# A hybrid decoder layer on eight cores: the sample's attention output in a pass of its own behind the gates, cache pages spread over the gates, modulation tiles in other stages, constants in one transfer

## Chip, cores and metric

One Trainium2 chip, all 8 cores, one launch. Core c works on half of the blocks of prompt c // 2 and on sample c. The metric is device time in microseconds (us) of the slowest core; smaller is better.

## What is computed

One layer, D_MODEL 2048, 16 heads of 128, for 4 prompts of 2048 tokens and 8 samples of one token, each sample with 16384 cached positions in pages of 128:

```
mod = silu(c) @ w_mod + b_mod            # shift1, scale1, gate1, shift2, scale2, gate2; 12288 columns
h = RMSNorm(x) * (1 + scale1) + shift1
q, k, v, B, C, h_conv, gate_A, gate_B = split(h @ w_in)
o_A = stick_breaking_attention(q, k, v)  # strictly causal; the sample attends to its pages
o_B = B * causal_conv3(C * h_conv)
merged = sigmoid(gate_A) * (o_A @ w_attn_out) + sigmoid(gate_B) * (o_B @ w_conv_out)
x = x + gate1 * (merged @ w_out)
h = RMSNorm(x) * (1 + scale2) + shift2
x = x + gate2 * SwiGLU(h)                # d_ff 5632
y = RMSNorm(x)
```

Outputs are y, the new k and v, and the last rows of the convolution's input.

## The kernel before

Each core holds its 1024 prompt tokens and its sample's token as columns 0 to 1023 and 1024 (NS) of transposed activations: features on the 128 partitions, 16 feature blocks (KC), 1025 columns (TOK). A product of 128 output features is a helper, `single`: for each of the three column groups G3 (342, 342, 341) it takes a PSUM bank and runs 16 accumulating matmuls. Each of the five engines runs a program written out by hand (`pe_prog`, `act_prog`, `dve_prog`, `pool_prog`, `sp_prog`); semaphores tie them. `tick(key)` marks an instruction, `at(key)` is what a waiter waits for.

**Weights.** `weight_tiles()` lists every weight tile in order of use, with its slot. A tile is 2048 x 256 float32 in HBM, cast to bf16 on its way (1 MB in SBUF); a `w_co` tile is half of that. There are five slots of 8 KB per partition (rings of 3 or 4 while attention uses the rest). `pool_prog` issues the loads on the queue of GpSimd (POOL), and a tile is loaded when the one before it in its slot has been used (`done_with`, recorded in `released`, in the order of TensorE's program). The cache pages (0.5 MB each in SBUF, 128 for K and 128 for V) are indirect transfers on the same queue; there are six page buffers (NPG), and page i + 6 is loaded when page i has been used.

**Order of the stages on TensorE.**
1. `mod(t)` for the first 16 of 48 `w_mod` tiles (32 matmuls of 2 columns each), ring of five banks. After the sixth, `stat` sums the squares of the own tokens over partitions; the mods behind it stand behind it in the program.
2. q: 16 heads, eight `w_q` tiles, ring of four slots, ring of eight banks. Meanwhile VectorE (DVE) squares the other core's tokens (`x_oth`, in two halves) and scales them, ScalarE (ACT) modulates them into `hTo`.
3. k and v of heads 0 and 1, then attention: 384 steps, with k, v, the first 27 of 72 convolution products and one sample operation for every second step in between. Of `sample_ops()` an op ("K", c, i) or ("V", c, i) uses one page (16 matmuls of 128 columns, or 4 of 512); "carry" and "turn" belong to a chunk of 16 pages.
4. `tail`: the remaining 45 convolution products, with the remaining 68 sample operations spread over 39 of them. Then DVE copies bank 7 to `oacc`, TensorE does `os`, and DVE writes the sample's output into column NS of `oT`.
5. The gates: for each c of 16: gate_A, `w_ao` on `oT`, gate_B, `w_co`; `mod(16 + c // 2)` when c is odd.
6. `mix`: for each c, `w_out` on `mergedT`, `mod(24 + c)`, and `stat` of block c - 1. The residual on DVE needs `x_own`, loaded a second time on SyncE's queue (SP) in four parts once the last gate products are done. Then mods 40 to 47, the second norm, and the feed-forward network (FFN) in two halves of 22 `w_fi` and 16 `w_fo` tiles.
7. The last norm and 16 blocks of y, written by SP.

The inverse root of each norm: DVE scales and adds EPS (`var`), ACT takes the root (`root`), DVE the reciprocal (`inv`). `sp_prog` loads 18 small constants one after another, transposing most by 4-byte elements, before `x_own`; ACT and DVE wait for all of them.

Of the kernel before, what the change touches and what calls it, by code (L numbers as in the profile page):

```python
# [14 lines left out]
D = 2048  # L15
KC = 16
# [15 lines left out]
G3 = [(0, 342), (342, 342), (684, 341)]  # L32
H3 = [(0, 347), (347, 347), (694, 347)]
NSLOT = 5
NPG = 6
# [25 lines left out]
def weight_tiles():  # L61
# [100 lines left out]
def attention_plan():  # L162
# [34 lines left out]
    rest = conv[27:]  # L197
    tail = []
    left = sops[so:]
    for i, (key, n, ns) in enumerate(rest):  # L200
        a, b = i * len(left) // (len(rest) - 6), (i + 1) * len(left) // (len(rest) - 6)
        tail.append((left[a:b], key))
    return steps, plan, tail


def build_core_program(nc, T, known):
    with ExitStack() as st:
# [28 lines left out]
        ones_f, ones_b = const([128], F32), const([128], BF16)  # L236
        ident_b, tri_b, cmp_b, mask_b = (const([128], BF16) for _ in range(4))
        m_all, m_before, sel = const([128], F32), const([128], F32), const([4, 4], F32)
        flag, bsb, bias_s = const([1], F32), const([16], F32), const([1], F32)
        gm2, gf2, gfin = const([16, 2], F32), const([16, 2], F32), const([16], F32)  # L240
        bm2, cw, stc = const([96, 2], F32), const([8, 3], F32), const([8, 2], F32)
        modT, A1, A2 = const([96, 2], F32), const([16, 2], F32), const([16, 2], F32)
# [4 lines left out]
        htmp, ncar, cum, stmp = const([16], F32), const([1], F32), const([1], F32), const([8], F32)  # L247
# [6 lines left out]
        cT, ptb = mem(QO0, [16, 2], F32), mem(QO0 + 128, [128], I32)  # L254
# [50 lines left out]
        steps, plan, tail = attention_plan()  # L305
# [39 lines left out]
        def pe_prog(e):  # L345
# [52 lines left out]
            def stat(tag, k, sq, sbanks, groups):  # L398

                for n, (n0, nw) in enumerate(groups):  # L400
                    if k == 0:
                        claim(sbanks[n])
                    ins = e.matmul(banks[sbanks[n]][:, 0:nw], lhsT=ones_b, rhs=sq[:, n0:n0 + nw], start=(k == 0), stop=(k == KC - 1))
                ins.then_inc(s_pe.h, s_pe.tick("stat", tag, k))
                for n, b in enumerate(sbanks):
                    freed[b] = (s_dve, ("var", tag))
# [14 lines left out]
            for c in range(H):  # L421
# [3 lines left out]
                if c % 2:  # L425
                    done_with("w_q", c // 2)
                if c in (7, 9):
                    hb = 0 if c == 7 else 1
                    b = bank(("statq", hb))
                    for k in range(KC):  # L430
                        e.wait_ge(s_dve.h, s_dve.at("sqq", hb, k))
                        ins = e.matmul(bk(b), lhsT=ones_b, rhs=hTo[:, k, hb * 512:(hb + 1) * 512], start=(k == 0), stop=(k == KC - 1))
                    ins.then_inc(s_pe.h, s_pe.tick("statq", hb))
                    freed[b] = (s_dve, ("varq", hb))
# [161 lines left out]
            for ops, key in tail:  # L596
                for op in ops:
                    sample(op)
                fill(key, 0, KC)
            e.wait_ge(s_dve.h, s_dve.at("oacc"))  # L600
# [6 lines left out]

            for c in range(KC):
                wv = weights("w_g", c)
                single(wv, 0, KC, hT, G3, ("ga", c), s_act)  # L610
                if c % 2 == 0:
                    wa = weights("w_ao", c // 2)
                if c == 0:
                    e.wait_ge(s_dve.h, s_dve.at("os"))
                single(wa, c % 2, KC, oT, G3, ("ao", c), s_dve)
                if c % 2:
                    done_with("w_ao", c // 2)
                single(wv, 1, KC, hT, G3, ("gb", c), s_act)
                done_with("w_g", c)
                if c % 2 == 0:  # L620
                    wc = weights("w_co", c // 2)
                if c == 0:
                    e.wait_ge(s_dve.h, s_dve.at("cb", 7, 2))
                single(wc, c % 2, 8, oconvT, G3, ("co", c), s_dve)
                if c % 2:
                    done_with("w_co", c // 2)
# [750 lines left out]
```

## Time and profile before

| | |
|---|---|
| median of 3 runs | 3164.42 us (3158.8 to 3269.04) |
| the profiled execution | 3170.8 us; span of the slowest core (0) 3169.3 us, of the others 3147.3 to 3166.2 |
| TensorE busy | 2756.5 us (87%), mean granted clock 0.95 |
| DVE, ACT, GpSimd busy | 817.9, 844.8, 357.7 us |
| DMA | 383.47 MB written at a mean of 121 GB/s; POOL's queue 64.2% of the 16 engines' span, SP's 6.8% |
| chain that ended last | TensorE 79%, DMA 12%, SP's queue 2%, DVE 2% |

The stretches in the rows below follow the stages; a stage's own limit is read from its row, not from the averages. Matmul durations in the profile overlap (310 ns each for 342 columns, issued every 146 ns), so starts are compared, not durations summed. The granted clock is a share of 2.4 GHz, 0.5 being 1.2 GHz.

### The profile page before, as it was taken

What the parts mean: (1) busy time and instruction counts of PE and PEld (TensorE: products, weight loads), DVE (VectorE), ACT (ScalarE), POOL (GpSimd) and SP (SyncE); (2) the same over time, 40 slices, a digit from 0 to 9 for tenths busy, and PEclk for the clock granted to TensorE, in tenths of its full rate; (3) what the DMA queues carried; (4) which work ended last, traced back from release to release, by engine and by line L of the source; (5) the groups of instructions that cost most, each with busy time, mean ns of one, the idle gap of its engine ahead of it and who ended that gap; (6) DMA issues with size and microseconds to landing.
All of it is one profiled execution on the core that took longest, in us unless ns stands there. A gap on an engine that the chain in (4) does not pass through costs nothing.

```text
span 3169.3 us, 55201 instructions; the slowest of 8 cores (3147.3 to 3169.3 us)
## 1 busy us (share of the span) xinstructions
PE 2756.5 (87%) x21142; PEld 1802.8 (57%) x21142; DVE 817.9 (26%) x1604; ACT 844.8 (27%) x1617; POOL 357.7 (11%) x482
## 2 busy tenths in 40 slices
PE   0259999999999999776799998886999999999992
PEld 0136766666566565443466665554666666666661
DVE  0036234444444444311121111123111111111114
ACT  0234166666666665200011110112100000100010
POOL 1000012222222221232000000000000000000000
PEclk9779999999999999888899999897999999999996
DMA  6896579989999998999865647998433344433335
GB/s 55 194 198 131 107 127 153 158 147 153 153 148 156 154 153 138 152 171 173 72 97 97 103 80 136 208 174 154 80 69 70 65 80 92 78 69 68 66 55 106
DMA packets 137102, 383.47 MB, mean 121 GB/s; under 512 B 57864, under 2 KB 66192, under 8 KB 116368
## 3 DMA queue, kind: packets, MB, share of 16 engines
q0 software_dynamic: 65664, 329.28, 64.2%
q1 hardware_dynamic: 71184, 50.65, 6.8%
q8 instruction: 178, 2.92, 0.4%
q14 instruction: 76, 0.62, 0.1%
HBM read 683.94 MB, written 25.21 MB: 224 GB/s over the span
## 4 chain that ended last, share of the span: by engine, by line
PE 79%; DMA 12%; SPq 2%; DVE 2%; issue 1%; ACT 1%; another core or an unknown queue 1%; POOL 0%; ACTq 0%; DVEq 0%; POOLq 0%
PE bank L393 47%; PE bank L460 8%; PE bank L453 7%; DMA arena<-cache_v,arena 4%; PE bank L493 3%; PE bank L468 3%; DMA arena<-w_mod 3%; SPq L1210 2%; PE bank L574 2%; PE bank L585 2%; PE bank L547 2%; DMA arena<-cache_k,arena 2%; DMA arena<-x_own 2%; PE bank L571 2%; PE bank L526 1%
## 5 line engine op out<-in xcount | busy, mean ns | idle before, releaser
L393 PE MATMUL bank<-arena 128*128 128x342 bf16 (+1 forms) x10560 | 1560.3, 310 | 31.3 <-DVE arena L1069 10.0
L393 PEld LDWEIGHTS bank<-arena 128*128 128x128 bf16 x10560 | 1029.6, 98 | 554.4 <-issue 32.8
L460 PE MATMUL bank<-arena 128*128 128x256 bf16 (+1 forms) x2176 | 297.7, 273 | 5.2 <-DVE arena L932 3.7
L1026 DVE TENSOR_TENSOR arena<-arena 128x512 bf16<-128x512 f32 (+3 forms) x384 | 212.7, 555 | 304.7 <-ACT arena L765 269.9
L453 PE MATMUL bank<-arena 128*128 128x512 bf16 (+2 forms) x1280 | 275.3, 337 | 6.9 <-DVE arena L916 3.3
L765 ACT ACTIVATE arena<-bank 128x512 bf16<-128x512 f32 (+3 forms) x384 | 188.0, 490 | 270.2 <-PE bank L574 155.3
L818 ACT ACTIVATE arena<-bank 128x342 f32<-128x342 f32 x132 | 60.2, 456 | 699.5 <-PE bank L393 699.5
L460 PEld LDWEIGHTS bank<-arena 128*128 128x128 bf16 (+1 forms) x2176 | 199.4, 97 | 75.0 <-issue 22.5
L750 ACT ACTIVATE arena<-bank,arena 128x512 f32<-128x512 f32 (+3 forms) x384 | 220.9, 575 | 20.0 <-DVE arena L1026 16.1
L468 PE MATMUL bank<-arena 128*128 128x347 bf16 (+2 forms) x1152 | 214.5, 336 | 4.8 <-ACT arena L742 3.8
L1104 DVE TENSOR_TENSOR arena<-bank,arena 128x342 bf16<-128x342 f32 x132 | 68.1, 516 | 553.9 <-PE bank L393 553.9
L755 ACT ACTIVATE arena<-arena 128x512 bf16<-128x512 f32 (+3 forms) x384 | 200.8, 523 | 36.9 <-ACT arena L750 2.2
L382 PE MATMUL bank<-arena 128*128 128x2 bf16 x1536 | 45.3, 164 | 188.6 <-ACT arena L681 85.7
L1069 DVE SCALAR_TENSOR_TENSOR arena<-bank,arena 128x342 f32<-128x342 f32 x144 | 82.4, 573 | 373.7 <-PE bank L393 349.5
L1140 POOL DMA_INDIRECT arena<-cache_k,arena x128 | 121.3, 948 | 448.3 <-PE bank L493 235.8
L453 PEld LDWEIGHTS bank<-arena 128*128 128x128 bf16 x1280 | 114.8, 98 | 97.9 <-issue 18.0
L1140 POOL DMA_INDIRECT arena<-cache_v,arena x128 | 123.6, 965 | 383.6 <-PE bank L526 210.7
L493 PE MATMUL bank<-arena 128*32 128x128 bf16 x2048 | 139.8, 222 | 27.6 <-DMA arena<-cache_k,arena 27.5
L468 PEld LDWEIGHTS bank<-arena 128*128 128x128 bf16 x1152 | 114.4, 105 | 84.3 <-issue 17.3
L382 PEld LDWEIGHTS bank<-arena 128*128 128x128 bf16 x1536 | 44.4, 100 | 193.2 <-issue 191.2
L493 PEld LDWEIGHTS bank<-arena 128*32 128x32 bf16 x2048 | 117.6, 98 | 63.5 <-issue 63.2
L585 PE MATMUL bank<-arena 128*128 128x512 bf16 (+3 forms) x384 | 125.4, 327 | 6.8 <-DVE arena L1026 6.5
(119 smaller groups left out, 1512.1 us busy)
## 6 DMA issues: line engine op xcount, KB each, us to landing
arena<-w_mod POOLq DMA_DIRECT2D x48, 1024.0 KB, 21.3
arena<-w_fi POOLq DMA_DIRECT2D x44, 1024.0 KB, 9.5
arena<-w_fo POOLq DMA_DIRECT2D x32, 704.0 KB, 7.1
arena<-x_own SPq DMA_DIRECT2D x8, 2050.0 KB, 57.9
arena<-w_g POOLq DMA_DIRECT2D x16, 1024.0 KB
k_own<-arena SPq DMA_DIRECT2D x16, 512.5 KB
y_own<-arena SPq DMA_DIRECT2D x16, 512.5 KB, 14.3
arena<-w_q POOLq DMA_DIRECT2D x8, 1024.0 KB, 17.6
```

The costliest lines, as they stand in the source:

```text
L382: ins = e.matmul(banks[b][:, 2 * c:2 * c + 2], lhsT=wv[:, k, c * 128:(c + 1) * 128], rhs=scT[:, k, :], start=(k == 0), stop=(k == KC - 1))
L393: ins = e.matmul(banks[b][:, 0:nw], lhsT=wv[:, k, col * 128:(col + 1) * 128], rhs=src[:, k, n0:n0 + nw], start=(k == 0), stop=(k == nk - 1))
L453: ins = e.matmul(banks[b][:, 0:nw], lhsT=wv[:, k, (h % 2) * 128:(h % 2 + 1) * 128], rhs=src[:, k, n0:n0 + nw], start=(k == 0), stop=(k == ...
L460: ins = e.matmul(banks[b][0:tn, 0:256], lhsT=src[:, k, t0:t0 + tn], rhs=wv[:, k, :], start=(k == 0), stop=(k == KC - 1))
L468: ins = e.matmul(banks[b][:, 0:nw], lhsT=wv[:, k, col * 128:(col + 1) * 128], rhs=hT[:, k, n0:n0 + nw], start=(k == 0), stop=(k == KC - 1))
L493: ins = e.matmul(banks[6][32 * j:32 * j + 32, m * 128:(m + 1) * 128], lhsT=qblk[:, h, :], rhs=page[pg % NPG][:, h * 128:(h + 1) * 128], st ...
L585: e.matmul(banks[3][:, c0:512], lhsT=vv[(h // 2) % 2][:, kb, (h % 2) * 128:(h % 2 + 1) * 128], rhs=Wb[(t - 3) % 3][:, c0:512], start=first ...
L750: e.activation(out=Eb[t % 3][:, c0:512], in_=banks[t % 2][:, c0:512], func=AF.Exp, bias=bsb[:, h:h + 1], scale=1.0).then_inc(s_act.h, s_ac ...
L755: e.activation(out=LKb[t % 3][:, c0:512], in_=Eb[t % 3][:, c0:512], func=AF.Ln, bias=1.0, scale=1.0).then_inc(s_act.h, s_act.tick("LK", t))
L765: e.activation(out=XSb[(t - 1) % 2][:, c0:512], in_=banks[2][:, c0:512], func=AF.Exp, scale=-1.0).then_inc(s_act.h, s_act.tick("XS", t - 1))
L1026: e.tensor_tensor(out=Wb[(t - 1) % 3][:, c0:512], in0=Eb[(t - 1) % 3][:, c0:512], in1=XSb[(t - 1) % 2][:, c0:512], op=ALU.mult).then_inc(s ...
L1140: e.indirect_dma_start(out=page[i % NPG], out_offset=None, in_=src, in_offset=bass.IndirectOffsetOnAxis(ap=pidx[:, s:s + 1], axis=0)).then ...
```

## The change

- **Constants.** The small constants are packed on the host into one tensor [128, 363] and loaded by one transfer, followed by the page table, then `x_own`. The first four `w_mod` tiles are issued by POOL ahead of its memsets.
- **Norms.** `stat` multiplies by 1/2048 (`mean_b`), and ACT does ln(x + EPS) and exp(-0.5 ln) on the banks; `var` and `inv` on DVE are gone.
- **w_mod.** Tiles 16 to 23 go to the q stage, one behind every second head; 24 to 39 to the gates, one behind every c; 40 to 47 to the first half of the FFN.
- **Sample operations.** In the tail one stands ahead of every third product (15 in all); the other 53 are spread over the first 60 of 64 places in the gates (four for each c).
- **The sample's attention output.** `w_ao` on `oT` leaves column NS out (G3P: 342, 342, 340). Behind the gates `oacc` and `os` are done, then the eight `w_ao` tiles are loaded once more (`w_ao_s`) for 16 x 16 matmuls of one column each; DVE merges column NS, for which it kept the two gate factors. `mix` waits for that.

```diff
@@ weight_tiles
     for i in range(8):
         add("w_q", i, 16, 256, four)
+        add("w_mod", 16 + i, 16, 256, four)
...
             add("w_co", c // 2, 8, 256, five)
-        if c % 2:
-            add("w_mod", 16 + c // 2, 16, 256, five)
-    for c in range(16):
-        if c % 2 == 0:
-            add("w_o", c // 2, 16, 256, five)
         add("w_mod", 24 + c, 16, 256, five)
     for i in range(8):
-        add("w_mod", 40 + i, 16, 256, five)
+        add("w_ao_s", i, 16, 256, five)
+    for i in range(8):
+        add("w_o", i, 16, 256, five)
...
+            if half == 0 and j < 16 and j % 2:
+                add("w_mod", 40 + j // 2, 16, 256, five)
@@ attention_plan
+    tail = [([left.pop(0)] if i % 3 == 0 else [], key) for i, (key, n, ns) in enumerate(rest)]
+    places = 16 * 4 - 4
+    gate_ops = [left[i * len(left) // places:(i + 1) * len(left) // places] for i in range(places)] + [[]] * 4
@@ pe_prog
                 single(wv, c % 2, KC, hT, G3, ("q", c), s_act)
                 if c % 2:
                     done_with("w_q", c // 2)
+                    mod(16 + c // 2)
...
+            for c in range(KC):
+                wv = weights("w_g", c)
+                for op in gate_ops[4 * c]:
+                    sample(op)
+                single(wv, 0, KC, hT, G3, ("ga", c), s_act)
+                if c % 2 == 0:
+                    wa = weights("w_ao", c // 2)
+                for op in gate_ops[4 * c + 1]:
+                    sample(op)
+                single(wa, c % 2, KC, oT, G3P, ("ao", c), s_dve)
...
+                single(wc, c % 2, 8, oconvT, G3, ("co", c), s_dve)
+                if c % 2:
+                    done_with("w_co", c // 2)
+                mod(24 + c)
...
+            e.wait_ge(s_dve.h, s_dve.at("os"))
+            b = bank(("aos",))
             for c in range(KC):
...
+                    wv = weights("w_ao_s", c // 2)
+                for k in range(KC):
+                    ins = e.matmul(banks[b][:, c:c + 1], lhsT=wv[:, k, (c % 2) * 128:(c % 2 + 1) * 128], rhs=os_b[:, k:k + 1],
+                                   start=(k == 0), stop=(k == KC - 1))
...
+                    done_with("w_ao_s", c // 2)
...
-            e.wait_ge(s_dve.h, s_dve.at("co", KC - 1, 2))
+            e.wait_ge(s_dve.h, s_dve.at("merged_s"))
@@ act_prog
+            def inv_root(buf, tag, sbanks):
+                e.wait_ge(s_pe.h, s_pe.at("stat", tag, KC - 1))
+                for n, (n0, nw) in enumerate(G3):
+                    ins = e.activation(out=buf[:, n0:n0 + nw], in_=banks[sbanks[n]][:, 0:nw], func=AF.Ln, bias=eps[:, 0:1], scale=1.0)
+                ins.then_inc(s_act.h, s_act.tick("ln", tag))
+                e.wait_ge(s_act.h, s_act.at("ln", tag))
+                e.activation(out=buf, in_=buf, func=AF.Exp, scale=-0.5).then_inc(s_act.h, s_act.tick("rstd", tag))
@@ dve_prog
                     e.tensor_tensor(out=hTo[:, k, hb * 512:(hb + 1) * 512], in0=xq[hb][:, k, :], in1=xq[hb][:, k, :],
                                     op=ALU.mult).then_inc(s_dve.h, s_dve.tick("sqq", hb, k))
+                mod(16 + 2 * hb)
+                mod(17 + 2 * hb)
             for hb in range(2):
...
+                e.wait_ge(s_act.h, s_act.at("rstdq", hb))
                 for k in range(KC):
                     e.tensor_tensor(out=xq[hb][:, k, :], in0=xq[hb][:, k, :], in1=rstdq[hb], op=ALU.mult).then_inc(
                         s_dve.h, s_dve.tick("xrq", hb, k))
+                mod(20 + 2 * hb)
+                mod(21 + 2 * hb)
@@ sp_prog
-            for out, src in loads:
-                e.dma_start(out=out, in_=src, **NCD).then_inc(s_const.h, s_const.tick("in", by=16))
+            e.dma_start(out=const_block, in_=T["consts"]).then_inc(s_const.h, s_const.tick("c", by=16))
+            e.dma_start(out=ptb, in_=T["page_tbl"].partition_broadcast(128), **NCD).then_inc(s_const.h, s_const.tick("in", by=16))
```

## Rows read from the trace of the kernel before

**Rows 1.** Busy time by stage: stretch, length, engines, TensorE's clock, DMA share, GB/s

```profile
79.00:152.00 73.00, 18.61 (x240) 10.14 (x241) 1.76 (x10) 17.11 (x18) 3.17 (x6) 0.81 0.90 203
152.00:201.00 49.00, 9.55 (x323) 9.14 (x322) 28.68 (x37) 20.80 (x18) 5.27 (x10) 0.50 0.96 159
...
1300.00:1547.00 247.00, 171.65 (x1257) 102.69 (x1256) 44.64 (x98) 9.45 (x18) 62.10 (x67) 0.84 0.98 160
1547.00:1959.00 412.00, 402.32 (x2953) 269.47 (x2952) 75.81 (x154) 45.03 (x97) 21.13 (x40) 0.99 0.60 90
1959.00:2176.00 217.00, 150.98 (x1586) 102.81 (x1587) 60.94 (x121) 37.60 (x34) 17.41 (x33) 0.82 1.02 189
```

**Rows 2.** SP's queue in order of time: start, duration; x_own, behind the constants

```profile
78.44 8.08 SPq L1197 DMA_DIRECT2D arena<-x_own  x4
```

**Rows 3.** TensorE in order of time, from the first norm's statistics to attention

```profile
152.26 3.60 PE L382 MATMUL bank<-arena 128*128 128x2 bf16 x128
...
200.99 58.27 PE L393 MATMUL bank<-arena 128*128 128x342 bf16 x384 [5.23 <-DMA arena<-w_q]
...
322.92 14.05 PE L453 MATMUL bank<-arena 128*128 128x342 bf16 x80 [0.87 <-ACT arena L710]
```

**Rows 4.** DVE in order of time, in the q stage

```profile
244.69 9.72 DVE L883 TENSOR_TENSOR arena<-arena 128x512 bf16<-128x512 f32 x16 [48.05 <-DMA arena<-x_oth]
263.84 9.72 DVE L883 TENSOR_TENSOR arena<-arena 128x512 bf16<-128x512 f32 x16 [9.42 <-DMA arena<-x_oth]
```

**Rows 5.** TensorE's waits: line, what for, us in total, times, longest

```profile
PE bank L526 <- DMA arena<-cache_v,arena: 47.7, 18, 8.1
...
PE bank L493 <- DMA arena<-cache_k,arena: 27.5, 9, 8.6
```

**Rows 6.** TensorE in the tail: a convolution product, a K and a V operation

```profile
1304.65 2.54 PE L468 MATMUL bank<-arena 128*128 128x347 bf16 x16
...
1307.36 1.06 PE L493 MATMUL bank<-arena 128*32 128x128 bf16 x16
...
1310.82 0.40 PE L526 MATMUL bank<-arena 128*32 128x512 bf16 x4
```

**Rows 7.** Tiles w_ao, w_co, w_o and x_own, in that order: issue to landing

```profile
DMA to landing us min/median/max: 8.6/8.7/19.1
...
DMA to landing us min/median/max: 9.6/10.2/16.0
...
DMA to landing us min/median/max: 19.2/26.3/29.0
...
DMA to landing us min/median/max: 12.1/57.9/108.7
```

**Rows 8.** POOL's queue in one pair of gates, in order of time

```profile
1656.64 0.53 POOL L1131 DMA_DIRECT2D arena<-w_g  x1 [6.46 <-PE bank L393]
1660.13 0.53 POOL L1131 DMA_DIRECT2D arena<-w_co  x1 [2.97 <-PE bank L393]
```

**Rows 9.** TensorE in the mix stage: mods that wait for tiles, products of 48 matmuls

```profile
2049.90 0.99 PE L382 MATMUL bank<-arena 128*128 128x2 bf16 x32 [4.70 <-DMA arena<-w_mod]
...
2051.56 9.13 PE L393 MATMUL bank<-arena 128*128 128x342 bf16 x48
...
2071.35 0.94 PE L382 MATMUL bank<-arena 128*128 128x2 bf16 x32 [2.43 <-DMA arena<-w_mod]
...
2169.42 0.99 PE L382 MATMUL bank<-arena 128*128 128x2 bf16 x32 [5.06 <-DMA arena<-w_mod]
2175.75 308.89 PE L393 MATMUL bank<-arena 128*128 128x342 bf16 x2112 [5.34 <-DMA arena<-w_fi]
```

**Rows 10.** DVE in order of time: the second norm

```profile
2130.26 1.35 DVE L844 TENSOR_SCALAR arena<-bank 128x342 f32<-128x342 f32 x3 [1.26 <-PE bank L403]
2134.15 6.56 DVE L850 RECIPROCAL arena<-arena 128x1025 f32<-128x1025 f32 x1 [2.53 <-ACT arena L678]
2140.82 18.27 DVE L1087 TENSOR_TENSOR arena<-arena 128x1025 f32<-128x1025 f32 x16
```

More of the change, by code:

```diff
@@ L599, in pe_prog @@
                 fill(key, 0, KC)
+            for c in range(KC):
[9 more added lines that the diff above has]
+                if c % 2:
+                    done_with("w_ao", c // 2)
+                for op in gate_ops[4 * c + 2]:
+                    sample(op)
+                single(wv, 1, KC, hT, G3, ("gb", c), s_act)
+                done_with("w_g", c)
+                if c % 2 == 0:
+                    wc = weights("w_co", c // 2)
+                if c == 0:
+                    e.wait_ge(s_dve.h, s_dve.at("cb", 7, 2))
+                for op in gate_ops[4 * c + 3]:
+                    sample(op)
+                single(wc, c % 2, 8, oconvT, G3, ("co", c), s_dve)
+                if c % 2:
+                    done_with("w_co", c // 2)
+                mod(24 + c)
             e.wait_ge(s_dve.h, s_dve.at("oacc"))
@@ L643, in pe_prog @@
             stat("n2", KC - 1, sq2[(KC - 1) % 2], [5, 6, 7], G3)
-            for i in range(8):
-                mod(40 + i)
             use_ring([0, 1, 2, 3, 4, 5, 6, 7])
@@ L657, in pe_prog @@
                     done_with("w_fi", jj)
+                    if half == 0 and j < 16 and j % 2:
+                        mod(40 + j // 2)
                 e.wait_ge(s_dve.h, s_dve.at("ffb", half * HALF + HALF - 1, 2))
@@ L1074, in residual @@
                     s_dve.also(*key, n)
-            after("mod", 23)
+            after("mod", 39)
             for c in range(KC):
@@ L1088, in dve_prog @@
             sample_apply("n2", xT[:, :, NS], rstd2[:, NS:TOK], A2[:, :, 1], modT[:, 48:64, 1], hT2[:, :, NS])
-            for i in range(8):
-                mod(40 + i)
-            after("mod", 47)
             for half in range(2):
@@ L1105, in dve_prog @@
                                         op=ALU.mult).then_inc(s_dve.h, s_dve.tick("ffb", jj, n))
+                    if half == 0 and j < 16 and j % 2:
+                        mod(40 + j // 2)
+                if half == 0:
+                    after("mod", 47)
                 for c in range(KC):
                     residual(("ffo", half, c), c, GATE2)
-            var(rstd3, "n3", [5, 6, 7])
-            inv(rstd3, "n3")
+            e.wait_ge(s_act.h, s_act.at("rstd", "n3"))
             for c in range(KC):
@@ L1130, in load_weights @@
                     e.wait_ge(s_pe.h, s_pe.at("w", before[j]))
[L1131 removed]
+                e.dma_start(out=wslot[slot_of[j]][:, 0:nk * n], in_=T["w_ao" if name == "w_ao_s" else name][i]).then_inc(
                     s_w[slot_of[j]].h, s_w[slot_of[j]].tick(j, by=16))
@@ L1142, in load_page @@
                     s_pg[i % NPG].h, s_pg[i % NPG].tick(i, by=16))
+            first = sorted(j for j in range(len(tiles)) if j not in before and slot_of[j] < 4)
+            for j in first:
+                load_weights(j, False)
             e.memset(ones_f, 1.0)
             e.memset(ones_b, 1.0)
+            e.memset(mean_b, 1.0 / D)
             e.memset(m_all, 0.0)
@@ L1168, in pool_prog @@
             s_pool.also("consts")
-            first = sorted(j for j in range(len(tiles)) if j not in before and slot_of[j] < 4)
-            for j in first:
-                load_weights(j, False)
             late = sorted((min(j for j in range(len(tiles)) if slot_of[j] == 4),
```

167 lines of the change are left out of this document (71 added, 96 removed).

## The prediction, made before the changed kernel was run

> **What bounds the kernel now.** The stage rows come first [rows 1]; the profile's averages (TensorE 87%, the DMA engines not full) hide that the limit changes. In the gates TensorE is busy 402 of 412 us at a DMA share of 0.60. In three other stages it is DMA: 152 to 201 us (share 0.96, TensorE 9.6 of 49 us), the tail from 1300 to 1547 (0.98) and the mix from 1959 to 2176 (1.02). Second, the queues and engines in order of time. SP issues x_own only at 78.4 us, behind 18 constants [rows 2], so the statistics of the first norm end at 152.3 and q starts at 201.0 [rows 3]. In the tail TensorE waits for pages: 75 us in 27 waits [rows 5]. In the mix the mods wait for w_mod tiles, and the FFN starts on a wait for w_fi [rows 9].  Last, how long one tile takes. Full, the queue lands a tile each 6.2 us (2169.4 to 2175.8, allowing for the mod) [rows 9]; three tiles took 21.45 us while x_own was also in flight, 7.15 each (between the waits at 2049.90 and 2071.35: one w_o, two w_mod). The shortest landing of w_ao is 8.6 us and its median 8.7 [rows 7], so some 2.5 us lie around the 6.2. A page is half a tile: 3.1 us.
>
> The change mostly moves DMA out of DMA-bound stages into TensorE-bound ones. It pays as far as the receiving stages really have room, at the right moment.
>
> **Part 1, start.** Constants in two transfers let x_own be issued near 3 us instead of 78.4 [rows 2]. But ten w_mod tiles (six mods, four slots ahead) now share the engines with it: 10 x 1.05 + 8.4 MB = 18.9 MB. At 203 GB/s, the rate of 79 to 152 us [rows 1], that is 93 us, and with five for the last squares and matmuls the statistics end at 101, not 152.3. Between 189 GB/s (the mix's rate) and x_own getting more than its share once the ten tiles are in, 94 to 108; I take 100, a gain of **52 us**. Behind the statistics nothing shrinks: the ring of four lets six w_mod tiles and the first w_q be loaded only from there, seven tiles that took 48.7 us [rows 3] at a share of 0.96 [rows 1]. The shorter root chain is therefore free of effect here. Without that cover it would be worth the 7 us of part 6.
>
> **Part 2, q.** Stage before: 322.9 - 201.0 = 122 us [rows 3]. Added: eight mods of 0.9 us [rows 9], 7 us. And a wait that is not in the diff's words: DVE does mod 16 only behind the 16 squares of the first half of x_oth. The ring has eight banks; q0, q1, mod 16, q2, q3, mod 17 take 14, so the third group of six, q4, asks first for mod 16's bank, 30 us into the stage. The squares began 43.7 us into it and took 9.7 [rows 4]; two more weight tiles now fall into that time, which I put at 6 us. q4 then starts at about 60: a stall of 30 us (24 without the tiles' effect, 36 if x_oth gets half the rate). Mods 18 to 23 find their banks in time, as the second half was squared by 273.6, 72.6 us into the stage. The last mod delays DVE's halo copies, which the first k product waits for, by 1 to 2 us. Sum: 122 + 7 + 30 - 1 = 158, **+36 us**. Attention then starts 16 us early; its own work is the same.
>
> **Part 3, tail.** 45 products at 2.45 us (2.54 less the overlap with the next) are 110 us, 8 K at 1.0 and 7 V at 0.35 are 10 [rows 6]: 120 instead of 247 [rows 1]. DMA needs about nine tiles and 15 pages, 103 us, and fits. The 2.4 us for oacc and os go from here too. **-129 us**. Bounds: 0 to 15 us of page waits could stay; I take 0, as a page operation now comes each 7 to 8 us for a service of 3.1.
>
> **Part 4, gates.** Added on TensorE: 14 K and 35 V operations, 26 us [rows 6], carry and turn 1, eight more mods 7. Then the queue. For a pair of c the tiles are w_g, w_ao, w_co, w_mod, w_g, w_mod: six in five slots, so the slots rotate, and the next w_ao takes the slot of the last w_co. It is issued when the second w_co product is done and wanted after one mod, one operation and gate_A: 0.9 + 0.5 + 7.0 = 8.4 us later, where before w_ao took the last w_ao's slot and had 7 + 3.5 + 0.9 + 7 = 18. Landing on an idle queue is 8.7 [rows 7]. It is not idle: the next w_mod tile takes the slot of the pair's second w_g and is issued when gate_B is done, 4.1 us earlier, and one page stands between. Counted from w_ao's issue: w_mod until 2.1, page until 5.2, w_ao until 11.4, plus 2.5: 13.9, **5.5 us late**. The row that shows such queueing is w_co behind w_g, issued 3.5 us apart [rows 8], half a tile that takes 10.2 [rows 7]. After such an idle stretch TensorE runs a product in 9.1 us where 7.0 is usual (308.89 / 44) [rows 9], another 2. Six pairs at 7.5 and the last, without pages, at 4: **49 us**. Bounds: 0 (landing in 8.7), and 19.1, w_ao's longest, which it had behind a full page queue in the tail: 10.7 + 2, seven times, 89 us. The average load allows my value: 5.5 tiles and 6.5 pages are 54 us of DMA in a pair of 54 + 7.5. Sum: 26 + 1 + 7 + 49 = **+83 us**.
>
> What DVE does in that stage could also slow the issuing. The two issues above took 0.53 us each [rows 8], beside DVE's two-input operations. The Trainium skill (SBUF — State Buffer, section "SBUF: two separate sides") says that a DVE operation holding the shared port pair keeps GpSimd from writing descriptors. By that, each of the seven late tiles could wait for one DVE operation more (0.6 us for 512 columns [rows 4]), 4 us in all; by the trace nothing, which I use.
>
> **Part 5, behind the gates.** Before: from 1958.5, the last mod of the gates, to the FFN at 2175.75, 217 us. Now let E be the end of the gates. w_ao_s tiles 2 and 0 have landed; 3 is issued at E - 5, 1 and 4 at E - 1 and E, 5, 6, 7 and the first w_o as slots come free. x_own also starts at E - 5. That is seven tiles at 7.15 and 2.5 around them: mix starts at E + 48 (42 if x_own yields, 60 with a backlog from before). oacc, os and the merge hide in it; the 256 one-column matmuls too, at most as dear as eight mods, 8 us. Mix: 16 products at 7.0 and 16 stats at 0.4 are 119; w_o is wanted each 15 us and lands in time, and 2 us go to the clock. The second norm: DVE's scaling began 10.6 us after the statistics [rows 10]; now the reciprocal's 6.6 are gone, and a table load, three groups and one pass over 1025 columns remain, on ACT: 4 us; 18.3 of scaling and 1.5 for the last block: 25. FFN at E + 194: **-23 us**. What is late next is this chain, not w_fi, since five slots are free from the mix on.
>
> **Part 6, FFN and end.** Eight mods, +7, beside a DMA stage with room. The last norm's chain loses its reciprocal, 6.6 us [rows 10], and nothing covers it: -7.
>
> **Sum.** -52 + 36 - 129 + 83 - 23 + 7 - 7 = -85. From the profiled execution's 3170.8: 3086. That execution is 6.4 us above the median of the runs, 3164.4, so the time is **3080 us**, a ratio of 0.973.
>
> **Rivals.**
> 1. *The gates' queue keeps pace.* For it: 8.7 against 8.4 us. Against: w_mod is always issued just ahead. It takes away the 49: 3031.
> 2. *The backlog in the gates stays at tail level*, w_ao late by 10.7 each pair, and the pass behind the gates begins with it at E + 60: 3080 + 40 + 12 = 3132. For it: DMA load and TensorE time of a pair are equal within a microsecond.
> 3. *The early start gives nothing*, that is, the change doesn't do what it says: x_own only lands when the tiles do, and the stall in q eats the rest. Against: in the first 78 us no x_own was in flight at all [rows 2]. It takes away 52: 3132.
> 4. *Slower than before: the queue lags by several tiles all through the gates*, as in the mix, where w_o took 26.3 us [rows 7]. w_ao is then late by 18, the next w_g (lead 12) by 14, with 4 for the clock 36 for each of seven pairs instead of 7.5, 200 us more: 3280. It decides from a backlog of three tiles at w_ao's issue. Against: each wait lets the queue drain.
>
> **How the numbers follow.** Forecast 0.60, its own range 3060 to 3108 (1 in 5 of it above 3101); rival 1 0.14, rival 2 0.12, rival 3 0.10, rival 4 0.04. The range, 3035 to 3130, leaves out rival 4, the upper halves of 2 and 3 and the far side of 1. About 2% of this kernel's time, 63 us, is what a measurement can tell from no change, the line being 3101: faster 0.48 + 0.14 = 0.62, within 2% 0.12 + 0.12 + 0.10 = 0.34, slower 0.04.
>
> **What would show it.** Statistics end near 100 us and q starts near 149; one TensorE wait of about 30 us for a mod on DVE four heads into q; attention starts 16 us early and lasts as long; a tail of 120 us with hardly a page wait; in the gates one wait for w_ao of 5 to 6 us in each pair, none of size for pages or w_g; a pass behind the gates of 48 us, waiting for w_ao tiles; no wait for w_fi. I am wrong if w_ao's lateness differs, if x_oth lands elsewhere than 50 us after q's start, or if TensorE's clock falls in the gates.

## The result, and the profile after

The changed kernel took 3138.1, 3139.0 and 3141.6 us; the ratio to the kernel before, measured on the same chip, is **0.9922, with a 95% interval of 0.9897 to 0.9947**: about 25 us faster, by the 2% bound the same. The median of all six runs, 3233.55 us (3138.14 to 3387.38), cannot be read as its time: in the three others one die ran at a lower clock, which happens to the kernel before as well, and such runs are left out of every time and ratio here. The forecast, 3080 us in a range of 3035 to 3130, was wrong: under a third of the 85 us came, and the time lies outside the range.

Busy time by stage of the changed kernel, core 0, the columns as in [rows 1]:

```profile
0.00:101.00 101.00, 19.91 (x248) 10.83 (x249) 1.75 (x10) 17.11 (x18) 11.22 (x37) 0.89 0.90 190
101.00:152.00 51.00, 9.58 (x320) 9.06 (x318) 20.75 (x33) 22.44 (x21) 5.27 (x10) 0.50 0.97 154
152.00:318.00 166.00, 129.55 (x1055) 85.83 (x1056) 41.10 (x88) 46.96 (x100) 13.73 (x21) 0.88 0.81 157
...
1302.00:1421.00 119.00, 118.50 (x881) 77.33 (x882) 41.37 (x91) 6.69 (x14) 21.26 (x24) 1.00 0.88 132
1421.00:1948.00 527.00, 452.32 (x3578) 295.11 (x3575) 82.19 (x209) 55.49 (x107) 68.85 (x92) 0.93 0.83 132
1948.00:2153.00 205.00, 131.06 (x1080) 89.03 (x1080) 49.86 (x90) 39.02 (x37) 8.94 (x17) 0.79 0.68 136
```

| stage | before, us | predicted | after, us |
|---|---|---|---|
| start, to the first q product | 201.0 | 149 | 151.7 |
| q | 122 | 158 | 166.2 |
| k and v of the first heads | 57.7 | 57.7 | 65.4 |
| tail | 249 | 120 | 117.7 |
| gates | 409 | 492 | 527.0 |
| behind the gates, to the FFN | 217.3 | 194 | 205.8 |

The two stages that the change relieves came out as forecast, 49 us at the start and 132 in the tail. The loss against the forecast is in the stages that received tiles and pages, q and the gates, and in the one behind each of them. The FFN took 7 us more than before, and the end 16.6 less. With these two and the attention, which is the same, the table's stages sum to a span of 3137.4 against 3169.3 on core 0.

The answer to [rows 2] is SP's queue: x_own goes out behind two transfers.

```profile
1.06 0.38 SPq L1242 DMA_DIRECT2D arena<-consts  x1
1.50 0.42 SPq L1243 DMA_DIRECT2D arena<-page_tbl  x1
1.97 28.78 SPq L1239 DMA_DIRECT2D arena<-x_own  x4
```

TensorE in order of time through q and k/v, beside [rows 3], with the wait before each row in brackets:

```profile
151.72 16.86 PE L400 MATMUL bank<-arena 128*128 128x342 bf16 x96 [5.38 <-DMA arena<-w_q]
...
218.57 15.89 PE L400 MATMUL bank<-arena 128*128 128x342 bf16 x96 [34.43 <-DVE arena L872]
...
317.88 15.64 PE L461 MATMUL bank<-arena 128*128 128x342 bf16 x79 [1.87 <-DVE arena L924]
...
348.36 21.13 PE L468 MATMUL bank<-arena 128*128 128x256 bf16 x176 [4.35 <-DVE arena L959]
...
383.33 0.22 PE L555 MATMUL bank<-arena 128*128 128x128 bf16 x1
```

The stall at q4 is there, 34.4 us behind the bank of mod 16. VectorE shows why it is longer than the 30 forecast: the first half of x_oth is squared 56.9 us into q, not 43.7 [rows 4] or the 50 assumed.

```profile
208.63 9.72 DVE L911 TENSOR_TENSOR arena<-arena 128x512 bf16<-128x512 f32 x16 [61.39 <-DMA arena<-x_oth]
221.00 9.72 DVE L911 TENSOR_TENSOR arena<-arena 128x512 bf16<-128x512 f32 x16 [2.51 <-DMA arena<-x_oth]
```

In the tail no wait for a page is left of [rows 5]. These are TensorE's waits in the gates (line, what for, us in total, times, longest), and then the landing times of w_ao, beside [rows 7]:

```profile
PE bank L534 <- DMA arena<-w_ao: 25.6, 3, 10.6
PE bank L400 <- DMA arena<-w_ao: 18.8, 2, 9.7
PE bank L501 <- DMA arena<-w_ao: 17.7, 2, 9.4
PE bank L400 <- DMA arena<-w_g: 9.9, 1, 9.9
...
DMA to landing us min/median/max: 9.9/17.6/27.5
```

L501 and L534 are page operations that stand in TensorE's order behind the wait for the tile, so their waits are w_ao's as well: one a pair, 62 us in seven (8.9 each), against the 5.5 each of the forecast. The one wait for w_g, 9.9 us, stands in the first pair. One pair on GpSimd's queue, beside [rows 8], and TensorE where that w_ao ends the wait:

```profile
1543.91 0.58 POOL L1172 DMA_DIRECT2D arena<-w_g  x1 [5.92 <-PE bank L534]
1544.80 0.98 POOL L1181 DMA_INDIRECT arena<-cache_v,arena  x1 [0.30 <-issue]
1551.33 0.58 POOL L1172 DMA_DIRECT2D arena<-w_mod  x1 [5.56 <-PE bank L400]
1552.55 0.97 POOL L1181 DMA_INDIRECT arena<-cache_k,arena  x1 [0.64 <-issue]
1555.93 0.57 POOL L1172 DMA_DIRECT2D arena<-w_ao  x1 [2.42 <-PE bank L400]
1556.71 0.55 POOL L1172 DMA_DIRECT2D arena<-w_g  x1 [0.21 <-PE bank L534]
...
1573.26 9.09 PE L400 MATMUL bank<-arena 128*128 128x342 bf16 x48 [9.68 <-DMA arena<-w_ao]
```

Behind the gates, beside [rows 9] and [rows 10], TensorE takes w_ao_s tiles as they land and then waits for w_o; the second norm has lost its reciprocal:

```profile
1966.53 2.70 PE L650 MATMUL bank<-arena 128*128 128x1 bf16 x96 [13.79 <-DMA arena<-w_ao]
1974.71 0.99 PE L650 MATMUL bank<-arena 128*128 128x1 bf16 x32 [5.49 <-DMA arena<-w_ao]
...
2005.74 16.58 PE L400 MATMUL bank<-arena 128*128 128x342 bf16 x96 [7.18 <-DMA arena<-w_o]
...
2153.17 30.23 PE L400 MATMUL bank<-arena 128*128 128x342 bf16 x192 [24.12 <-ACT arena L848]
```

### The profile page after: what moved, and what is told of

It reads as the page before. It is cut to its first block, busy times and chain, and to the rows that moved or that the text cites. A ratio compares the mean times of both kernels' runs of the same rounds, so it can differ in the third digit from the quotient of the medians.

```text
span 3137.4 us, 55630 instructions; the slowest of 8 cores (3111.0 to 3137.4 us)
## 1 busy us (share of the span) xinstructions
PE 2741.9 (87%) x21273; PEld 1806.0 (58%) x21398; DVE 787.8 (25%) x1622; ACT 858.0 (27%) x1633; POOL 364.8 (12%) x491
## 4 chain that ended last, share of the span: by engine, by line
PE 82%; DMA 9%; another core or an unknown queue 3%; DVE 2%; ACT 2%; issue 1%; DVEq 0%; ACTq 0%; SPq 0%; POOL 0%; POOLq 0%
PE bank L400 47%; PE bank L468 8%; PE bank L461 7%; PE bank L476 5%; DMA arena<-w_ao 5%; PE bank L501 4%; PE bank L582 2%; PE bank L593 2%; PE bank L555 2%; PE bank L579 2%; PE bank L534 1%; DMA arena<-x_own 1%; DMA arena<-w_o 1%; DMA y_own<-arena 1%
## 5 line engine op out<-in xcount | busy, mean ns | idle before, releaser
L400 PE MATMUL bank<-arena 128*128 128x342 bf16 (+1 forms) x10560 | 1577.6, 311 | 103.1 <-DVE arena L872 34.4
L400 PEld LDWEIGHTS bank<-arena 128*128 128x128 bf16 x10560 | 1027.2, 98 | 635.4 <-issue 114.1
L461 PE MATMUL bank<-arena 128*128 128x342 bf16 (+2 forms) x1258 | 272.0, 338 | 8.7 <-DVE arena L943 3.3
L476 PE MATMUL bank<-arena 128*128 128x347 bf16 (+2 forms) x1152 | 191.8, 315 | 4.9 <-ACT arena L777 3.9
L461 PEld LDWEIGHTS bank<-arena 128*128 128x128 bf16 x1280 | 115.4, 98 | 99.7 <-issue 18.8
L501 PE MATMUL bank<-arena 128*32 128x128 bf16 x2048 | 138.9, 222 | 20.2 <-DMA arena<-w_ao 17.7
L476 PEld LDWEIGHTS bank<-arena 128*128 128x128 bf16 x1152 | 109.5, 99 | 68.9 <-issue 10.8
L501 PEld LDWEIGHTS bank<-arena 128*32 128x32 bf16 x2048 | 116.4, 98 | 52.9 <-issue 52.7
L593 PE MATMUL bank<-arena 128*128 128x512 bf16 (+3 forms) x374 | 121.5, 325 | 7.4 <-DVE arena L1053 6.9
L582 PE MATMUL bank<-arena 128*128 128x512 bf16 (+3 forms) x375 | 121.8, 325 | 4.7 <-issue 1.0
## 6 DMA issues: line engine op xcount, KB each, us to landing
arena<-w_ao POOLq DMA_DIRECT2D x16, 1024.0 KB, 17.6
```

The lines of the kernel that those rows point to most:

```text
L400: ins = e.matmul(banks[b][:, 0:nw], lhsT=wv[:, k, col * 128:(col + 1) * 128], rhs=src[:, k, n0:n0 + nw], start=(k == 0), stop=(k == nk - 1))
L461: ins = e.matmul(banks[b][:, 0:nw], lhsT=wv[:, k, (h % 2) * 128:(h % 2 + 1) * 128], rhs=src[:, k, n0:n0 + nw], start=(k == 0), stop=(k == ...
L476: ins = e.matmul(banks[b][:, 0:nw], lhsT=wv[:, k, col * 128:(col + 1) * 128], rhs=hT[:, k, n0:n0 + nw], start=(k == 0), stop=(k == KC - 1))
L501: ins = e.matmul(banks[6][32 * j:32 * j + 32, m * 128:(m + 1) * 128], lhsT=qblk[:, h, :], rhs=page[pg % NPG][:, h * 128:(h + 1) * 128], st ...
L582: e.matmul(banks[2][:, c0:512], lhsT=tri_b, rhs=LKb[(t - 1) % 3][:, c0:512], start=first, stop=last, skip_group_check=True).then_inc(s_pe. ...
L593: e.matmul(banks[3][:, c0:512], lhsT=vv[(h // 2) % 2][:, kb, (h % 2) * 128:(h % 2 + 1) * 128], rhs=Wb[(t - 3) % 3][:, c0:512], start=first ...
```

## The experiments

All stages below are read on core 0. Each batch of runs has its own runs of the kernel before (median 3170.7 us in experiments 1, 2, 3 and 6, 3179.9 in 4, 5, 7 and 11, 3167.3 in the others), so ratios are compared, not times across batches.

**1. Only the order of the gates' slots.** Six tiles a pair rotate through five slots, so w_ao takes the slot that w_co frees late. Here each tile of a pair takes a slot that frees early for it:

```
...
+        if at:
+            slot[now:] = [at[3], at[1], at[4], at[2], at[5], at[3]]
+        at = slot[now:]
...
```

> The changed kernel with the same tiles in the same order, and only another slot for five of the six tiles of a pair of gates, so that each next tile takes the slot that comes free earliest before its need (w_ao that of the last w_ao, w_g that of the first w_mod). Theory A, the slot's late release makes w_ao late: the seven waits of about 10 us and the clock's part go, the gates take 527 - 85 = about 440 us, and the kernel 3055. Theory B, the DMA engines are simply full in the gates (54 us of service against 54 of TensorE in a pair): the waits move to other tiles, the gates stay above 500 us and the kernel above 3120.

Ratio 0.9771 (0.970 to 0.984), against the changed kernel's 0.9922: some 48 us, in an interval widened by one of the three runs (3075, 3084 and 3114 us). The gates took 452 us instead of 527, with the same tiles, pages and products. TensorE's waits for tiles there, in two rows in order of time:

```profile
1485.77 1.87 PE L505 MATMUL bank<-arena 128*32 128x128 bf16 x16 [3.66 <-DMA arena<-w_ao]
...
1569.77 1.86 PE L505 MATMUL bank<-arena 128*32 128x128 bf16 x16 [4.71 <-DMA arena<-w_g]
```

Its stage row has the DMA engines full, and TensorE at work 442 of 460 us:

```profile
1421.00:1881.00 460.00, 442.12 (x3638) 293.10 (x3637) 83.17 (x211) 53.92 (x106) 69.81 (x93) 0.97 0.99 157
```

(The slowest core, 7, has 16.9 us of such waits.) So the engines could carry the load; a tile issued early enough may land late. The landing of w_ao is even longer here (15.1/26.4/37.8 us over the run, w_ao_s included), and costs almost nothing. What the change lost in the gates is a lead, not bandwidth.

**2. One w_mod tile a pair in the gates, the other eight in the mix.**

```
-        add("w_mod", 24 + c, 16, 256, five)
+        if c % 2:
+            add("w_mod", 24 + c // 2, 16, 256, five)
...
         add("w_o", i, 16, 256, five)
+        add("w_mod", 32 + i, 16, 256, five)
```

> The changed kernel with eight w_mod tiles in the gates (behind every second c) instead of sixteen; the other eight stand in the mix, behind every second product. A pair of gates then has five tiles in five slots, and w_ao takes the last w_ao's slot. Theory A (late release): no waits in the gates, about 435 us, the mix some 10 us longer because its tiles land slower beside x_own: 3065. Theory B (full engines): the pair's load falls from 54 to 48 us, so the waits shrink but do not vanish: gates 470, 3095. A third, that w_mod in the mix makes it DMA-bound again as before: mix 40 us longer, 3090 to 3100 with the gates mended.

Two runs took 3063.3 and 3064.5 us (3165.7 to 3176.9 before), too few for an interval. Five tiles in five slots do not rotate, so each takes its predecessor's slot; TensorE's only wait of size in the gates was 5.4 us, for w_co. The gates took 438.5 us; from their end to the FFN it was 212 instead of 206. This does by another way what experiment 1 did, and it doesn't tell the tile's load from the rotation; experiment 1 does.

**3. w_g's load put two pages later in GpSimd's queue**, since it was issued 0.8 us behind w_ao.

```
+                    released.insert(pgs[1] + 1, ("w", before[j]))
+                    del released[i]
```

> The changed kernel, but in each pair of gates the load of the second w_g tile, which was issued 0.8 us behind w_ao, is held back until two page operations later. Theory C, tiles issued together are moved together and so land together: w_ao lands in about 12 us instead of 17, its waits fall from 10 to about 5 us, and the kernel gains 30 to 40 us. Theory D, the queue is first in, first out: what stands behind w_ao does not matter, its landing stays 17 us and the kernel stays within 5 us of 3139.

Two runs took 3157.8 and 3162.0 us, no gain; the gates took 534 us. The waits for w_ao, 62.1 us in the changed kernel, were 51.4 in seven, 1.5 us less each, and w_g's grew from 9.9 to 23.4:

```profile
PE bank L534 <- DMA arena<-w_ao: 18.5, 3, 8.3
PE bank L501 <- DMA arena<-w_ao: 17.0, 2, 9.6
PE bank L534 <- DMA arena<-w_g: 16.8, 2, 12.3
PE bank L400 <- DMA arena<-w_ao: 15.9, 2, 8.7
PE bank L400 <- DMA arena<-w_g: 6.6, 1, 6.6
```

The median landing of w_ao went from 17.6 to 15.3 us. So a tile issued right behind slows the one ahead, by this one profile, but by some 2 of the 17 us.

**4. The pages back in the tail**, all else as in the changed kernel (`gate_ops = [[]] * 64`).

> The changed kernel with the last 52 pages and the rest of Sample's products back in the tail, as before the change; the gates keep two w_mod tiles a pair and the same slots, and no pages. The tail should go back to about 247 us (118). Theory A (w_ao is late in the gates because its slot comes free late, behind w_g'', whatever else is queued): the waits of 7 pairs stay at 8 us or more each, sum 60 or more, the pages' own work and part of the clock's loss go, gates 527 - 26 - 10 = about 490, time 3139 + 129 - 36 = about 3232, ratio 1.019. Theory B (the pages in GpSimd's queue and on the DMA engines make w_ao late): the waits fall under 3 us a pair, gates 527 - 26 - 50 - 17 = about 434, time 3139 + 129 - 93 = about 3175, ratio 1.00.

Ratio 1.0151 (1.012 to 1.018), against the changed kernel's 0.9922, so the pages' move by itself is worth 2.3%, some 73 us: the tail is 249 us again. The gates took 476.5 us. TensorE's waits in them:

```profile
PE bank L402 <- DMA arena<-w_ao: 42.0, 7, 6.7
PE bank L402 <- DMA arena<-w_g: 10.1, 2, 5.6
```

Neither theory had it: 6.0 us a pair where one said 8 or more and the other under 3. Two thirds of w_ao's lateness is there without any page, a third (2.9 us a pair) comes with the pages. The median landing of w_ao's tiles was 14.0 us, against 17.6 with them.

**5. Only the start**, on the kernel before: one transfer of constants and the first weights ahead of the memsets.

> The kernel before with only the start of the change: all constants in one transfer, the first four weight tiles issued ahead of GpSimd's memsets. The w_mod tiles, the pages and the projection stay where they were. Both theories expect the statistics to end near 101 us and the q projections to start near 152 (201 before). Theory A (the start's gain is a plain shift that reaches the end): span shorter by about 49, time about 3172 - 49 = 3123, ratio near 0.984. Theory B (x_oth is issued with the q projections and lands 50 us or more behind them, whatever precedes; the earlier start meets the same transfer, and the k and v stage or the attention give part of it back): 3123 + 15 to 30 = 3140 to 3155, ratio 0.990 to 0.994.

Ratio 0.9856 (0.983 to 0.989): 46 us, nearly the 49 by which q starts earlier. Without w_mod tiles in the q stage the two halves of x_oth land 47 and 70 us behind their issue, and the attention starts at 331.1:

```profile
151.14 58.65 PE L398 MATMUL bank<-arena 128*128 128x342 bf16 x384 [4.54 <-DMA arena<-w_q]
...
273.46 14.05 PE L458 MATMUL bank<-arena 128*128 128x342 bf16 x80 [0.87 <-ACT arena L715]
...
331.13 0.22 PE L552 MATMUL bank<-arena 128*128 128x128 bf16 x1
```

In the changed kernel the same start reaches the attention at 383.3, later than the 380.6 before the change.

**6. VectorE's part of w_mod 16 and 17 moved ahead of the first half's squares, of 18 and 19 ahead of the second's**, so that mod 16's bank doesn't wait for x_oth.

> The changed kernel with VectorE's mods 16 and 17 ahead of the first 16 squares of x_oth and 18 and 19 ahead of the second 16. Theory A, TensorE's 34 us wait in q is the bank of mod 16 held behind x_oth: it goes, a wait of 5 to 10 us for the squares at the first statistics stays, q takes 135 to 142 us instead of 166, and the kernel gains 25 to 30 us: 3110. Theory B, the wait only moves to the next thing that needs x_oth (statistics, halo): q stays above 155 and the gain is under 10 us.

Ratio 0.9906 (0.988 to 0.993), within the interval of the changed kernel's; the q stage took 161.5 us instead of 166.2. The stall at q4 is gone and stands at the first statistic of x_oth, behind the squares that began at 230.6:

```profile
241.16 5.79 PE L440 MATMUL bank<-arena 128*128 128x512 bf16 x15 [30.16 <-DVE arena L872]
```

**7. The same, and the statistics two heads later in TensorE's order**: `if c in (9, 11)`.

> The changed kernel with VectorE's w_mod products 16 to 19 ahead of the squares of x_oth, and the two statistics of x_oth in TensorE's order behind q projections 9 and 11 instead of 7 and 9 (ScalarE's part two later as well). The run with the VectorE half alone had the 30 us wait move from the q projection to the second statistic, where x_oth was the late one. Theory A (x_oth simply comes late, and work placed ahead of its first reader hides it): the wait in this stage falls from 30 to 0 to 5 us, attention starts 20 to 28 us earlier, the gates' own waits are set by their slots and stay, so the time is 3139 - 25 = about 3114, ratio near 0.984. Theory B (the normalised x_oth now comes later than the k and v stage wants it, which waits instead): attention starts at most 8 us earlier, time 3131 to 3139, ratio 0.990 to 0.993.

Ratio 0.9961 (0.994 to 0.998), slower than the changed kernel's 0.9922; the attention started at 392.0. The wait was 30.8 us again, now at q8, where a bank is asked for that mods 18 and 19 hold behind x_oth.

**8. Everything in q placed for a late x_oth**: mods 16 to 20 ahead of the squares, statistics at heads 11 and 13.

> The changed kernel, w_mod tiles left in the q stage, but nothing waits for x_oth before it can be there: VectorE takes the products 16 to 20 ahead of the squares, and the statistics stand behind q projections 11 and 13, ScalarE's normalising behind 13 and after. Theory A (the bytes add up: at some 155 GB/s, with 2 MB of weights each 30 us, the 8.4 MB of x_oth take about 85 to 95 us, and a reader placed there waits for nothing): no wait over 6 us in the q stage, attention starts at 345 to 355 instead of 383, time 3139 - 30 = about 3109, ratio 0.983. Theory B (each reader put later only moves the landing later, as in the two runs before: another wait of 20 to 30 us appears): attention starts 375 or later, time 3132 to 3165, ratio 0.990 to 0.996.

Ratio 0.9983 (0.995 to 1.001). The big stall fell to 5.0 us, but x_oth now landed 96 and 121 us behind its issue, past the 85 to 95 allowed, and its consumers behind q waited instead:

```profile
245.87 9.72 DVE L912 TENSOR_TENSOR arena<-arena 128x512 bf16<-128x512 f32 x16 [18.06 <-DMA arena<-x_oth]
...
312.03 8.76 PE L461 MATMUL bank<-arena 128*128 128x342 bf16 x48 [13.94 <-DVE arena L924]
```

The attention started at 374.5 on core 0 and at 391.7 on core 5, and the spans of the cores lay between 3105 and 3155 us, so core 0 flatters this version. The DMA queues from 150 us to 246, when the first half had landed; q0 is GpSimd's, with the weights, q1 is SP's, with x_oth (packets, MB, share of the engines' time):

```profile
q0 software_dynamic: 1879, 13.66, 82.1%
q1 hardware_dynamic: 2366, 4.81, 18.0%
```

**9. w_mod 16 to 23 out of the q stage**: the gates carry 16 to 31, the mix 32 to 39.

```
         add("w_q", i, 16, 256, four)
-        add("w_mod", 16 + i, 16, 256, four)
...
-        add("w_mod", 24 + c, 16, 256, five)
+        add("w_mod", 16 + c, 16, 256, five)
...
         add("w_o", i, 16, 256, five)
+        add("w_mod", 32 + i, 16, 256, five)
```

> The same without the changed slots: the changed kernel with w_mod 16 to 23 out of the q stage, 16 to 31 in the gates, 32 to 39 in the mix. Theory A: attention starts near 331 (383), the gates' waits stay as in the changed kernel (slots), 3139 - 50 + 5 = 3094, ratio 0.978. Theory B (something later takes the start back): 3125 to 3145, ratio 0.988 to 0.994.

Ratio 0.9802 (0.978 to 0.982), 1.2% or 38 us under the changed kernel's 0.9922. The attention starts at 333.0, 50 us earlier; the gates take 523 us, as in the changed kernel; and 6 us more pass between gates and FFN. The q stage has no stall:

```profile
152.00:271.00 119.00, 117.05 (x776) 76.04 (x779) 40.01 (x80) 45.64 (x97) 9.45 (x13) 0.98 0.76 163
```

**10. One w_ao_s tile used for all 16 outputs**, seven not loaded: Sample's column is not projected as the reference does; this prices the pass.

> The changed kernel with the projection of Sample's attention output made from one weight tile: w_ao_s tile 0 is used for all 16 outputs, tiles 1 to 7 are not loaded, so Sample's column of the output is not the reference's. It prices the pass. Theory A (the pass is eight tiles at 7.2 us each, and nothing behind it is later): the mix starts 14 to 18 us behind the gates' end instead of 58, time 3139 - 43 = about 3096, ratio 0.978. Theory B (the w_o tiles and x_own, which come onto the engines sooner and together, end last in the mix): the mix takes 25 us longer, time about 3120, ratio 0.986.

There is no ratio for it; the profiled execution, 3104.7 us, is read by stages. The mix starts 20 us behind the gates instead of 58, the FFN 166 instead of 206. The w_o tiles and x_own that now follow sooner cost nothing. Seven tiles are worth 38 to 40 us, 5.5 each.

**11. Slots and q stage as in 1 and 7 together.**

> The order of the slots in the gates (as in the run that changed it alone, fast runs 3075 to 3084) together with the two edits of the q stage. Theory A (the two stages are independent, the gains add): 3078 - 25 = about 3053, ratio near 0.963. Theory B (in the gates the DMA engines are full at a share of 0.99 once the slots no longer bind, and they work off a backlog built up since the attention; the earlier start only raises the gates' waits from 8 to 20 to 30 us): about 3070 to 3080, ratio 0.969 to 0.972.

Ratio 0.9759 (0.974 to 0.978), 2.0% or 64 us under experiment 7, which has the same q stage: the slots' gain alone. The q stage had its 30.9 us wait still and the attention started at 389.1, no earlier than before, so the run doesn't tell what an earlier start would meet. TensorE's waits for tiles in the gates were 30.2 us, against 8.4 in experiment 1 on the same core; why is not shown.

**12. Slots as in 1, tiles as in 9.**

> The changed kernel with w_mod 16 to 23 taken out of the q stage: the gates carry 16 to 31 (two a pair, as in the changed kernel), the mix carries 32 to 39 (one a w_o tile), and the gates' tiles take the slots of the run in which only their order was changed. Theory A (the start's gain is lost because the q stage's w_mod tiles share the DMA engines with x_oth; without them q takes about 122 us and the attention starts near 331, as in the run of the start alone; the gates keep their 460 us; the mix pays 5): 3075 - 50 + 5 = about 3030, ratio 0.955. Theory B (the engines' backlog at the gates, share 0.99, takes the earlier start back in waits): 3065 to 3080, ratio 0.967 to 0.971.

Ratio **0.9619 (0.959 to 0.965)**, the fastest version, about 120 us under the kernel before and 3% under the changed kernel. The slots are worth 1.8% or 58 us here (beside experiment 9). The attention starts at 330.0, and the start's 50 us pass through gates in which the DMA engines are full, with 18.4 us of waits for tiles:

```profile
1367.00:1829.00 462.00, 441.25 (x3583) 291.59 (x3581) 80.91 (x201) 55.57 (x107) 68.79 (x91) 0.98 0.99 149
1829.00:2040.00 211.00, 137.13 (x1336) 94.91 (x1336) 52.36 (x105) 39.00 (x37) 13.19 (x25) 0.80 0.89 172
```

## Why the prediction was wrong, step by step

**Part 1, start: right.** The statistics ended at 100.8 (100 forecast), q began at 151.7 (149), and experiment 5 shows that this gain reaches the end when nothing takes it back. Rival 3, as worded, fell: x_own did land early. That its gain is lost anyway is part 2's doing.

**Part 2, q: mechanism right, size off, and its second half missing.** The stall was where it was forecast. The failed term is "I put at 6 us": the w_mod tiles delayed x_oth by 13 us. Until the first half landed, GpSimd's queue moved 7.2 MB, against 5.3 in experiment 9: two tiles more, which at the prediction's own 6.2 us are 12.4. And "Attention then starts 16 us early" took the 57.7 us of k and v products as unchanged; they lost another 8: 4.4 for v_own's store, the rest probably for a slower clock (0.95 in that stage, 1.00 before). The attention started 3 us late instead. The two stages took +52 where +36 stood. The larger error was of view: the stall was taken for a matter of banks, with the landing nearly fixed. Experiments 6 to 8 gave the banks and the readers other places and the wait only moved, because the landing of x_oth moved with it: 47 and 71 us without w_mod tiles (experiment 9), 59 and 71 in the changed kernel, where the stall itself stops the tiles, 83 and 95 (experiment 6), 84 and 96 (experiment 7), 96 and 121 where TensorE no longer stalled and so kept asking for weights (experiment 8). In experiment 8 x_oth moved at 69 GB/s over its 121 us (8.4 MB), and at 50 of 194 GB/s until its first half had landed. The Trainium skill (DMA: Bandwidth & Descriptors, section "Queues, rings and completion order") says that each DMA engine takes turns among the queues it has work for, a packet at a time. The rows of experiment 8 agree if the profile's packets are the ones meant: 2366 against 1879 of them, near equal turns, but of 2.0 KB on SP's queue and 7.3 KB on GpSimd's, so that x_oth had 26% of the bytes and 18% of the engines' time, not half. No run changed the size of its packets.

**Part 3, tail: right**, 117.7 us for 120, with no wait for a page. Before, it was 249 us from the attention's end at 1300 to the first gate product at 1549.5; the stage row's 247 stopped short of that.

**Part 4, gates: the step that cost most.** The place, the number and the cause of the waits were right: w_ao, once a pair, because its slot comes free late (experiment 1 shortens the stage by 75 us by the slots alone). The failed term is the landing, "13.9, 5.5 us late". It was counted from w_ao's issue with one w_mod tile and one page ahead. The queue in the rows above shows what stood there as well: w_g and a page, issued 12 and 11 us before w_ao, and still on the engines. The DMA share was 0.47 from 1544 to 1547 and 1.03 from there to 1574. From 1543.9 three tiles at 6.2 and two pages at 3.1 end at 1568.7, and with 2.5 around them at 1571.2; TensorE resumed at 1573.3. The other 2 us are near the 1.5 of the tile issued behind (experiment 3). I had let the engines fall idle before w_mod's issue because the average load of a pair left 7.5 us free, but that idle time lies mostly behind w_ao's landing (share 0.34 from 1580 to 1590), not ahead of its issue. Waits and clock together were 527 - 409 - 34 = 84 us where 49 stood: 72 of waits, of which the first pair's 9.9 for w_g was not forecast at all, and a remainder of 12, which fits the clock, whose granted level was 0.93 of full speed in this stage (0.99 before). The step's upper bound, 89, was nearly reached. Of rival 2 one half, a lateness in each pair of 9 where it said 10.7, is what happened, though in the pair shown by a queue of four pieces and not by a backlog kept from the tail: in the tail no page came late. Without pages the lateness was still 6.0 (experiment 4), where the prediction had 2 for a pair without them ("at 4", 2 of it the clock's), so most of the miss is not the pages'.

The issues of GpSimd took 0.55 to 0.58 us in the rows above (0.53 in [rows 8]), at most 0.05 us more, so taking nothing for VectorE was right. The 4 us that the prediction set beside it do not follow from the section it named. By the Trainium skill (SBUF — State Buffer, section "SBUF: two separate sides") a VectorE operation with two SBUF inputs takes the shared pair only against a GpSimd operation that reads SBUF; what keeps GpSimd from writing descriptors is one in a 2-port mode.

**Part 5, behind the gates: size off.** The term that was too small is "seven tiles at 7.15 and 2.5 around them". The pass took 58 us, not 48, and rival 2 had given 60. TensorE took the later tiles 7.2 to 8.2 us apart, not 7.15, and the first wait was 13.8 us, for tiles issued as the gates ended. Experiment 10 prices the seven tiles at 38 to 40. The second norm's 24.1 us and the absence of a wait for w_fi were as forecast.

**Part 6: right for the FFN and the norm's chain**; the end was 10 us shorter than that. VectorE waits nine times for a store of y_own in both kernels, 15.3 us before and 10.2 now, and from its last block to the end it is 12.2 and 7.6 us. Why the stores went faster stays open.

**Sum.** From -85: +3 at the start, +8 in q, +8 in k and v, -2 in the tail, +35 in the gates, +11 behind them and -10 at the end give the -32 us of core 0's span. The ratio's 25 us are less, as the profiled execution of the kernel before, 3170.8, lies above most of its other runs (3158.8 to 3173.7). The costs of parts 2, 4 and 5 that were put too low are all a landing beside other DMA, and they fell to the same side together, which neither the range nor the chances allowed for.

## What to carry to other kernels

Moving transfers from a DMA-bound stage to a TensorE-bound one pays only if each tile is still issued early enough for the longer landing: add up all that was issued since the engines were last idle, not what stands directly ahead. When a ring of n buffers is given n + 1 tiles a round, each tile's lead changes, and which slot it inherits can matter more than the added load (75 us of the gates on core 0, and 48, 64 and 58 us of the kernel in the three pairs of versions that differ in the slots alone). And where a wait moves each time its reader is moved, look for what the late transfer shares its engines with, and take that away (38 us in experiment 9, where three ways of moving the readers gained nothing). To judge what a transfer gets beside another queue, look at the packets of both and their sizes.

## What the runs showed of the hardware that was not expected

A large transfer alone on its queue gets less the better the rest of the kernel runs: x_oth's second half landed after 71 us beside a TensorE that stalled and after 121 beside one that did not. Its queue moved more packets than the other in that stretch, 2366 against 1879, and had only 18% of the engines' time: 0.12 us of an engine for each packet of 2.0 KB, 0.67 for each of 7.3 KB. At a DMA share of 0.99, and with w_ao's tiles landing after a median of 26.4 us over the run, TensorE waited only 8.4 us for tiles in 452 (experiment 1, core 0); at a share of 0.83 it waited 72 in 527: the share says nothing of whether transfers hurt. The granted clock of the gates went with the waits, not with the pages: 0.93 of full speed with 72 us of waits and pages there, 0.93 with 52 us and the pages in the tail (experiment 4), 0.97 and 0.98 with pages and 8 and 18 us of waits (experiments 1 and 12).
